# Router on un-normalised turned rows, and gathers by strided weights, in a hybrid block with a mixture of experts

## The edit

- The rows are turned without being normalised, in halves, the first ones between the last products of the output projection. The layer norm is folded: the router's weights are multiplied by `ln1_g` ahead of time, their column sums and the part of `ln1_b` are spread by one matmul, and each row's scale and shift are applied to the logits.
- The router's products go to four column tiles of 32 (`bank[32 * q:32 * q + 32]`), and a matmul with `pick` adds the four and turns them back.
- Only the normalised row (without gain and bias) is rounded into `h1hi` and `h1lo`, contiguously. The gather reads its weights from them with a step of four elements, and the copies out of PSUM apply gain and bias per channel, in two instructions for one.
- The layer norm's output, scaled by alpha, is made by GpSimd after the first gathers, for the first merge.
- The last rows' output projection is done by halves of the columns, and idle TensorE is filled with 3, 3, 22 and 10 spare transposes where there were 24.

```diff
-        rw = sb("rw", [P, KC, NG + NE])
+        rw = sb("rw", [P, KC, 32])
+        pick = sb("pick", [P, NG + NE])
+        spare = sb("spare", [P, 1])
+        rsum = sb("rsum", [P, 2, NG + NE])
+        rterm = sb("rterm", [P, 2, NG + NE])
+        gx = sb("gx", [P, 2, KC])
...
-            pool.wait_ge(s_lnp, 64)
+            pool.wait_ge(m_disp, 1)
+            pool.memset(comb[:, 1, :].bitcast(F32), 0.0).then_inc(m_acc, 2)
+            pool.memset(moe_r[:, moe_at[0] - 2 * D:moe_at[0]].bitcast(F32), 0.0).then_inc(m_ylo, 2)
+            pool.wait_ge(s_lnA, 1)
+            pool.wait_ge(m_wcur, 1)
+            pool.wait_ge(m_xgd, 2)
             for t in range(TB):
-                pool.wait_ge(s_zT, 2 * t + 2)
-                affine(t, work, ln1p, s_h1)
-            pool.wait_ge(m_disp, 1)
-            pool.memset(comb[:, 1, :].bitcast(F32), 0.0).then_inc(m_zero, 1)
-            pool.memset(moe_r[:, moe_at[0] - 2 * D:moe_at[0]].bitcast(F32), 0.0).then_inc(m_ylo, 2)
+                pool.wait_ge(s_z1, t + 1)
+                affine(t, acc, ln1p, s_acc)
...
+            act.wait_ge(s_lnp, 64)
+            act.activation(lflat, lflat, ACT.Copy, scale=ALPHA).then_inc(s_lnA, 1)
+
+            def turned_out(t, half):
+
+                act.wait_ge(s_yT, 2 * t + half + 1)
+                act.activation(yT[:, 4 * half:4 * half + 4, t * P:(t + 1) * P],
+                               bank[:, 2 * t + half, :].rearrange("p (k t) -> p k t", t=P), ACT.Copy)\
+                    .then_inc(s_yTo, 1)
+
+            def layer1(t):
+
+                act.wait_ge(s_nmr, t + 1)
+                act.wait_ge(s_yTo, 2 * t + 2)
+                act.activation(work[:, t, :], work[:, t, :], ACT.Identity, bias=mv[:, t, 5:6], scale=mv[:, t, 4:5])\
+                    .then_inc(s_z1, 1)
+
+            def layer1_rounded(t):
+
+                act.wait_ge(s_z1, t + 1)
+                act.activation(h1hi[:, t, :], work[:, t, :], ACT.Copy).then_inc(s_h1hi, 1)
+
+            act.activation(spare[:, :], ident[:, 0:1], ACT.Sqrt)
+            turned_out(0, 0)
+            turned_out(0, 1)
             root(0)
-            turned_rows(0, s_zT, 0, "ln1_g", "ln1_b", s_h1Ta)
+            layer1(0)
+            turned_out(1, 0)
+            turned_out(1, 1)
             root(1)
-            turned_rows(0, s_zT, 0, "ln1_g", "ln1_b", s_h1Ta, KC // 2)
-            turned_rows(1, s_zT, 0, "ln1_g", "ln1_b", s_h1Ta)
-            for t in range(TB):
-                act.wait_ge(s_h1, t + 1)
-                act.activation(part_rows(h1hi, t), by_rows(t), ACT.Copy).then_inc(s_h1hi, 1)
-            for t in range(TB):
-                act.activation(acc[:, t, :], work[:, t, :], ACT.Copy, scale=ALPHA).then_inc(m_acc, 1)
+            layer1_rounded(0)
+            layer1(1)
+            layer1_rounded(1)
             act.wait_ge(s_re, 1)
             act.activation(rt[:, 8, :, 0:2 * NG + 1], rt[:, 7, :, 0:2 * NG + 1], ACT.Exp).then_inc(s_rex, 1)
 
             def gathered(b):
 
-                return act.activation(xg[:, 2 * b:2 * b + 2, :].rearrange("p k s -> p (k s)"),
-                                      bank[:, 2 + b % 2, :], ACT.Copy)
+                for k in (2 * b, 2 * b + 1):
+                    last = act.activation(xg[:, k, :], bank[:, 2 + b % 2, (k % 2) * 2 * P:(k % 2 + 1) * 2 * P],
+                                          ACT.Identity, bias=gx[:, 1, k:k + 1], scale=gx[:, 0, k:k + 1])
+                return last
...
+            def turn_half(t, half):
+
+                pe.wait_ge(s_y1, 2 * t + half + 1)
+                for k in range(4 * half, 4 * half + 4):
+                    last = pe.transpose(bank[:, 2 * t + half, k % 4 * P:(k % 4 + 1) * P],
+                                        work[:, t, k * P:(k + 1) * P], ident[:, :])
+                last.then_inc(s_yT, 1)
+
+            def route(t, half):
+
+                pe.wait_ge(s_yTo, 2 * t + half + 1)
+                for q in range(4):
+                    k = 4 * half + q
+                    last = pe.matmul(bank[32 * q:32 * q + 32, 4 + t, 0:P], rw[:, k, :], yT[:, k, t * P:(t + 1) * P],
+                                     start=(half == 0), stop=(half == 1))
+                if half:
+                    last.then_inc(s_rp, 1)
+
+            for c in range(4, KC):
+                for j in range(2):
+                    out_part(c, 0, j)
+            for c in range(4, KC):
+                out_part(c, 1, 0)
+            pe.wait_ge(s_mixp, KC)
+            turn_half(0, 0)
+            turn_half(0, 1)
+            for c in range(4, KC):
+                out_part(c, 1, 1)
+            turn_half(1, 0)
+            route(0, 0)
+            route(0, 1)
+            turn_half(1, 1)
+            stay_warm(7, 3)
+            route(1, 0)
+            route(1, 1)
+            stay_warm(7, 3)
             for t in range(TB):
-                for c in range(4, KC):
-                    out_part(c, t)
-
-            turn_rows(s_z1, 2, s_zT)
-            for t in range(TB):
-                pe.wait_ge(s_h1Ta, t + 2)
-                if t:
-                    pe.wait_ge(s_h1Td, 1)
-                for k in range(KC):
-                    last = pe.matmul(bank[0:NG + NE, 4 + t, 0:P], rw[:, k, :], hT[:, k, t * P:(t + 1) * P],
-                                     start=(k == 0), stop=(k == KC - 1))
-                last.then_inc(s_rtT, 1)
-            for t in range(TB):
-                pe.wait_ge(s_rtTo, t + 1)
-                last = pe.transpose(bank[:, 6, t * 32:t * 32 + NG + NE], lgT[0:NG + NE, t * P:(t + 1) * P],
-                                    ident[0:NG + NE, 0:NG + NE])
+                pe.wait_ge(s_rpo, t + 1)
+                last = pe.matmul(bank[:, 6, 32 * t:32 * t + NG + NE], lgp[:, t, :], pick[:, :], start=True, stop=True)
             last.then_inc(s_rt, 1)
-            stay_warm(7, 24)
+            stay_warm(7, 22)
 
             pe.wait_ge(s_mask, 1)
             mask = rt[:, 12, :, :]
@@ -1251,6 +1309,7 @@
             pe.matmul(bank[:, 7, 0:NE], tri[:, 2 * P:3 * P], mask[:, 0, :], start=True, stop=False)
             pe.matmul(bank[:, 7, 0:NE], tri[:, 2 * P:3 * P], mask[:, 1, :], start=False, stop=True)\
                 .then_inc(s_tot, 1)
+            stay_warm(6, 10)
...
-                                             part[:, t, k * P:(k + 1) * P],
+                                             by_rows(part, t)[:, k // 4, k % 4, :],
...
-            pe.wait_ge(s_h1hi, TB)
-            pe.wait_ge(s_h1lo, TB)
-            gather(0)
-            gather(1)
+            for step in range(TB * 2):
+                t, part = divmod(step, 2)
+                pe.wait_ge((s_h1hi, s_h1lo)[part], t + 1)
+                for k in range(4):
+                    last = pe.matmul(bank[:, 2 + k // 2, (k % 2) * 2 * P:(k % 2 + 1) * 2 * P],
+                                     by_rows((h1hi, h1lo)[part], t)[:, k // 4, k % 4, :],
+                                     disp[:, t].rearrange("p e s -> p (e s)"),
+                                     start=(step == 0 and k % 2 == 0), stop=(step == 2 * TB - 1 and k % 2 == 1))
+                    if step == 2 * TB - 1 and k % 2:
+                        last.then_inc(m_xg, 1)
...
+            g1, b1 = (vcol[:, ROW[n]:ROW[n] + KC].unsqueeze(2).broadcast_to([P, KC, NG + NE]) for n in ("ln1_g", "ln1_b"))
+            rb1 = glu[:, :, :].rearrange("p c t -> p (c t)")[:, 0:KC * (NG + NE)].rearrange("p (k n) -> p k n", k=KC)
+            rw1 = rw[:, :, 0:NG + NE]
+            dve.wait_ge(s_small, 16 * 10)
+            dve.wait_ge(s_poolin, 1)
+            link(dve.tensor_tensor(rb1, rw1, b1, ALU.mult))
+            link(dve.tensor_tensor(rw1, rw1, g1, ALU.mult))
+            dve.tensor_reduce(rsum[:, 0, :], rw1.rearrange("p k n -> p n k"), AX.X, ALU.add)
+            link(dve.tensor_reduce(rsum[:, 1, :], rb1.rearrange("p k n -> p n k"), AX.X, ALU.add))
+            dve.wait_ge(s_idf, 1)
+            dve.tensor_reduce(pick[:, :], ident[:, :].rearrange("p (q n) -> p n q", q=4)[:, 0:NG + NE, :], AX.X,
+                              ALU.add).then_inc(s_rsum, 1)
...
+            def residual_stats(t, j):
+
+                dve.wait_ge(s_y1, 2 * t + j + 1)
+                half_stats(t, work[:, t, j * HALF:(j + 1) * HALF], j)
+
+            def scale_and_shift(t):
+
+                inverse_std(t)
+                dve.scalar_tensor_tensor(out=mv[:, t, 5:6], in0=mv[:, t, 0:1], scalar=-1.0, in1=mv[:, t, 4:5],
+                                         op0=ALU.mult, op1=ALU.mult).then_inc(s_nmr, 1)
+
+            def part_sums_out(t):
+
+                dve.wait_ge(s_rp, t + 1)
+                dve.tensor_copy(lgp[:, t, :], bank[:, 4 + t, 0:P]).then_inc(s_rpo, 1)
+
+            residual(0, 0)
+            residual(0, 1)
+            residual_stats(0, 0)
+            residual_stats(0, 1)
+            row_var(0, 2)
+            residual(1, 0)
+            residual_stats(1, 0)
+            scale_and_shift(0)
+            residual(1, 1)
+            residual_stats(1, 1)
```

(157 more changed lines are left out.)

## The computation

```python
def layer_norm(x, g, b):
    xf = x.astype(jnp.float32)
    mu = jnp.mean(xf, axis=-1, keepdims=True)
    var = jnp.mean(jnp.square(xf - mu), axis=-1, keepdims=True)
    return ((xf - mu) * lax.rsqrt(var + LN_EPS) * g + b).astype(x.dtype)

def hier_moe(x, rg, rg_b, re, re_b, wg, wu, wd):
    t = x.reshape(-1, D)
    pg = jax.nn.softmax((t @ rg).astype(jnp.float32) + rg_b, axis=-1)
    pg_top, g_idx = lax.top_k(pg, 1)
    le = ((t @ re).astype(jnp.float32) + re_b).reshape(-1, N_GROUPS, EXPERTS_PER_GROUP)
    le = jnp.take_along_axis(le, g_idx[:, :, None], axis=1)[:, 0]
    pe_top, e_idx = lax.top_k(jax.nn.softmax(le, axis=-1), TOP_K_INNER)
    pe_top = pe_top / jnp.sum(pe_top, axis=-1, keepdims=True)
    gate = pg_top * pe_top
    ...
    for e in range(N_EXPERTS):
        h = jax.nn.silu(t @ wg[e]) * (t @ wu[e])
        out = out + combine[:, e:e + 1] * (h @ wd[e]).astype(jnp.float32)
...
        mixed = jnp.sum(g * up, axis=2) @ w_out[l]
        h = layer_norm(DEEPNORM_ALPHA * h + mixed, ln1_g[l], ln1_b[l])
        moe = hier_moe(h, router_g[l], router_g_b[l], router_e[l], router_e_b[l],
                       expert_w_gate[l], expert_w_up[l], expert_w_down[l])
        h = layer_norm(DEEPNORM_ALPHA * h + moe, ln2_g[l], ln2_b[l])
```

## The kernel as it stood

| | before |
|---|---|
| median of three runs | 483.28 us |
| profiled execution, its own time | 484.37 us |
| its span | 482.6 us |
| TensorE busy | 453.7 us (94%) |
| VectorE busy | 251.5 us (52%) |
| ScalarE busy | 162.9 us (34%) |
| GpSimd busy | 57.2 us (12%) |
| mean granted TensorE clock | 0.975 |
| ScalarE's rounding of 1024 contiguous columns (L707) | 1056 ns mean |
| records of the gathers (L1260), one a product | 144 |
| moved by DMA | 140.89 MB, mean 292 GB/s |

### Its profile

One profiled execution on the slowest core, in us unless ns is written; L12 is line 12 of the kernel. 1 busy time (PEld: TensorE's weight loads), 2 busy tenths in 40 slices (PEclk: granted clock), 3 DMA queues, 4 the chain that ended last, 5 costly groups with the idle time before them and its releaser, 6 DMA issues.

```text
span 482.6 us, 6937 instructions
## 1 busy us (share of the span) xinstructions
PE 453.7 (94%) x2795; PEld 314.8 (65%) x2795; DVE 251.5 (52%) x508; ACT 162.9 (34%) x259; POOL 57.2 (12%) x63
## 2 busy tenths in 40 slices
PE   7999999999999999999769999999999999999880
PEld 6789999999999999988644334543444435443330
DVE  5069759988978668895581222222211313122247
ACT  4076475456564794530742000100022101101020
POOL 8845900000000000000810000000000000000000
PEclk9899999999999999999879999999999999999995
DMA  8991544543544458999806999999999999999912
GB/s 258 286 366 51 175 149 154 193 140 99 177 145 172 173 176 295 418 414 358 346 0 236 424 420 419 422 422 418 422 422 423 420 422 420 422 424 422 418 71 87
DMA packets 39147, 140.89 MB, mean 292 GB/s; under 512 B 6680, under 2 KB 10929, under 8 KB 26832
## 3 DMA queue, kind: packets, MB, share of 16 engines
q1 hardware_dynamic: 37856, 138.72, 73.6%
q10 hardware_dynamic: 752, 1.58, 0.9%
q0 software_dynamic: 512, 0.22, 0.3%
HBM read 139.46 MB, written 1.05 MB: 291 GB/s over the span
## 4 chain that ended last, share of the span: by engine, by line
PE 81%; DMA 8%; DVE 5%; SPq 5%; issue 1%; ACT 0%; DVEq 0%
PE bank L1074 19%; PE bank L1320 17%; PE bank L1345 10%; PE bank L984 6%; DMA ring<-in_expert_w_down_dram 6%; SPq L452 4%; PE bank L1211 4%; PE bank L955 4%; PE bank L1260 4%; PE bank L1199 4%; PE bank L1270 3%; DMA ring<-in_w_in_dram 2%; PE bank L1191 1%; PE bank L997 1%; PE bank L1009 1%; PE bank L1234 1%
## 5 line engine op out<-in xcount | busy, mean ns | idle before, releaser
L1320 PE MATMUL bank<-ring,gates 128*64 128x512 f32 x512 | 114.5, 599 | 2.5 <-DMA ring<-in_expert_w_up_dram 2.5
L1074 PE MATMUL bank<-rounded 128*128 128x256 f32 x768 | 95.0, 284 | 0.0
L1074 PEld LDWEIGHTS bank<-rounded 128*128 128x128 f32 x768 | 92.8, 192 | 0.8 <-issue 0.7
L1320 PEld LDWEIGHTS bank<-ring,gates 128*64 128x64 f32 x512 | 36.1, 138 | 72.1 <-issue 67.7
L1345 PE MATMUL bank<-ring,gates 128*64 128x512 f32 x256 | 57.8, 597 | 0.1
L1860 DVE SCALAR_TENSOR_TENSOR gates<-gates,bank 128x512 f32<-128x512 f32 x8 | 6.0, 748 | 78.5 <-PE bank L1320 78.5
L1493 DVE TENSOR_TENSOR rounded<-ring,rounded 128x1024 fp32r<-128x1024 f32 x32 | 37.0, 1218 | 11.1 <-ACT rounded L707 11.1
L1345 PEld LDWEIGHTS bank<-ring,gates 128*64 128x64 f32 x256 | 17.2, 136 | 33.6 <-issue 29.9
L1871 DVE TENSOR_TENSOR rounded<-bank,rounded 128x512 fp32r<-128x512 f32 x16 | 11.1, 691 | 52.1 <-ACT rounded L897 40.7
L707 ACT ACTIVATE rounded<-ring 128x1024 fp32r<-128x1024 f32 x32 | 31.2, 1056 | 4.2 <-PE bank L984 4.1
L984 PE MATMUL bank<-rounded 128*128 128x256 f32 x240 | 29.6, 284 | 0.0
(11 more groups left out here) (255 smaller groups left out, 549.6 us busy)
## 6 DMA issues: line engine op xcount, KB each, us to landing
ring<-in_expert_w_gate_dram SPq DMA_DIRECT2D x32, 1024.0 KB, 16.7
ring<-in_expert_w_up_dram SPq DMA_DIRECT2D x32, 1024.0 KB, 19.8
ring<-in_expert_w_down_dram SPq DMA_DIRECT2D x32, 1024.0 KB, 19.6
ring<-in_w_in_dram SPq DMA_DIRECT2D x10, 2048.0 KB, 7.8
ring<-in_w_branch_dram SPq DMA_DIRECT2D x2, 2048.0 KB, 8.2
ring<-in_w_out_dram SPq DMA_DIRECT2D x2, 2048.0 KB, 10.4
ring<-in_w_in_dram SPq DMA_DIRECT2D x3, 1024.0 KB, 14.2
ring<-in_w_in_dram SPq DMA_DIRECT2D x1, 1280.0 KB, 9.0
```

The lines of the kernel that those rows point to most:

```text
L1074: last = pe.matmul(bank[:, b, c * T:(c + 1) * T], w[wpart][:, k, at:at + P], hT_part[hpart][:, k, :], start=(k == 0 and hpart == wpart), s ...
L1320: last = pe.matmul(bank[CAP * e:CAP * e + CAP, part // 2, :], xg[:, FC * h + k, c:c + CAP], w[:, e, k * HALF:(k + 1) * HALF], start=(h == ...
```

## A guess before measuring

It took the router stage as bound by a serial chain through all engines while the weight stream stands still, with TensorE and DMA full later. Sum: 483.3 - 10 + 1.5 = 474.8 us, range 470.5 to 482.5.

## Measured

Run time went up by 0.86%.

The changed kernel takes 485.25 us, against 481.36 us of the kernel before in the same comparison: the ratio is 1.0086, 95% interval 1.0069 to 1.0103. It is slower by 3.9 us. The profiled executions differ less (spans of 483.6 and 482.6 us), because that of before, with 484.37 us, lay 3 us above its median. Far ahead of the router stage it had already fallen 1.9 us behind the trace of the changed kernel, so absolute times of the two can't be compared as they stand.

What follows compares the result with a forecast made beforehand.

Steps and rivals of the forecast that it cites:

- Where the stage is bound: Between output projection and experts: a serial chain through all engines, weight stream standing still; its loss moves the expert stage and end.
- The gain of the router stage, 10 us: Output projection to experts: 7.4 us on the way to the logits, 0.8 subtraction, 1.8 clock; together 10 us gained.
- the path to the logits: From the output projection's end to the first step on the logits: about 6 us instead of 13.4, 7.4 us gained.
- the second subtraction: Rest subtraction in the router stage, ahead of the first gather: becomes contiguous, about 0.8 us gained.
- The 1.8 us that the clock was to give back: Router stage and first gather (3.78 us, a late one 2.18), granted clock 0.82: shorter gaps give 1.8 us back.
- The price of the strided weight loads, 1.5 us: 128 loop gathers and the first 16 load weights with a stride of four: 1.5 us lost, as loads may hide.
- the strongest way to the other side: Gathers: strided loads don't hide, some 90 ns on each of 144 matmuls, 13 us, giving 486 us; slower had 0.13.
- The copies in halves with gain and bias, and the postponed scaled output, hide: Gathers and first merge: the doubled gather copies and the postponed scaled output should hide; no cost was counted.

## Afterwards

### Why the prediction was wrong

The prediction was 474.8 us, and faster; the kernel became slower, 485.25 us for 481.36. The main cause is the read of the gather's weights with a step of four float32 elements. In the expert loop it makes the weight load of each product 329 ns long instead of 192, and a group of 16 products 4.01 us instead of 2.18. There are eight such groups in the loop, where TensorE is full: 8 x 1.83 = 14.6 us more work. Before, TensorE was at times held up there by the weight stream, which hid 3.2 us of it (by difference), so from the restart of the stream to the end the profiled execution became only 11.4 us longer (238.2 us for 226.8). The shorter router stage gives 8.5 us. With contiguous reads put back, and nothing else changed (the gathered channels then stand in another order than the reference's), the kernel took 473.28 us; with strided reads and contiguous rounding alone in the kernel before, it took 492.24 us.

- **Where the stage is bound: right.** The claim was that the router stage is a serial chain during which the weight stream stands still, so that a shorter stage moves the whole expert loop. The first expert part ended at 245.40 us for 255.80, and the stream's next load was issued right behind it, at 245.44 us for 255.85. Of these 10.4 us, 1.9 us are an early lead of that execution: the output projection's weights were already asked for at 180.29 us for 182.23, after a stretch with a granted clock of 1.00 for 0.84.
- **The gain of the router stage, 10 us: 1.5 us too much.** Up to the first gather 8.2 us were counted (7.4 for the path to the logits, 0.8 for the second subtraction). From the load of the projection's weights to the first gather it was 56.7 us for 65.2, 8.5 us less. The path from the projection's end to the logits shrank by 9.8 us, but the projection became 1.6 us longer; the subtraction takes 1.13 us for 1.89 in the chain. The router's products in four column tiles took 0.65 and 0.85 us for the two row tiles, at a granted clock of 1.00, where the 32 records of before took 4.86 us at 0.74. The 1.8 us that the clock was to give back did not come: the first gather took 4.05 us for 3.78 with its strided loads, TensorE then waited 0.73 us for ScalarE's copies, and the first 16 expert products took 3.65 us for 4.64 (granted clock 1.00 for 0.78). From the first gather to the restart of the stream it is 8.5 us after the change for 8.4 before.
- **The price of the strided weight loads, 1.5 us: this step failed.** It was set at 10 ns a product, on the thought that the load hides behind a product of 256 columns. The records of neighbouring loads overlap (192 ns long, 123 ns apart), so a group's pace is its time divided by 16. Sixteen contiguous loads took 1.97 us, 123 ns each, level with their products (2.18 us for the 16); sixteen strided ones took 3.81 us, 238 ns each, and set the pace. Each product came 115 ns later: 128 x 115 ns = 14.7 us in the loop. The prediction named this as the strongest way to the other side, with 90 ns a product and 486 us. The kernel went that way. That 486 us is so close is partly luck, as a product cost more than 90 ns, but some of it filled waits for weights.
- **The price stood in the trace of before.** ScalarE's strided read of 1024 columns took 2.12 us where a contiguous one took 1.056: 1.04 ns more for each element. For 128 weights that is 133 ns, an estimate from those two durations, and the weight load became 329 - 192 = 137 ns longer. That the cause inside the two engines is the same isn't shown; the sizes agree.
- **The copies in halves with gain and bias, and the postponed scaled output, hide: right** within the uncertainty for the copies. With single copies, without gain and bias, the kernel took 484.9 us; the one visible wait for the copies is the 0.73 us above. GpSimd had finished the scaled output at about 260.2 us (its last instruction began at 257.80 us and took 2.35 us), and the first merge on VectorE began at 261.13 us, right behind VectorE's own instruction before it (260.47 us, 0.75 us long), so it did not wait for it; no run took that part away by itself.

With gathers whose weights were read at steps of 1, 2, 4 and 8 elements, a load took 189, 194, 329 and 337 ns. The Trainium skill, on the page "SBUF — State Buffer", section "Door 1: The DMA port swizzle", states that SBUF is read in lines of 16 bytes, and that at least two hits in a line are wanted for full bandwidth. The four loads here agree with that: two float32 to a line cost next to nothing, and one to a line is slow, whether the next weight lies 16 or 32 bytes on. The same note names 4 float32 as how far one can stride for free; if that is read as a step of four, the measured 329 ns contradict it.

The strided load took no longer at a lower clock. In the first gather of the changed kernel the clock was 0.58 on the mean (1.00 is the upper of its two levels, 2.4 GHz, and 0.50 the lower, 1.2 GHz), and its strided loads took as long as those of the loop at 1.00 (the window's busy time of PE, PEld, DVE, ACT and POOL, the clock, DMA share and GB/s; then the loads in ns, min/median/max):

```profile
236.97:241.00 4.03, 4.03 (x16) 3.85 (x16) 3.58 (x19) 0.32 (x1) 2.06 (x2) 0.58 0.43 183
```

```profile
L1339 PEld LDWEIGHTS bank<-rounded x16: 308/332/336, 237.0 to 240.5; 128*128 128x128 f32 x16
```

In sum, the profiled pair has 11.4 - 8.5 = 2.9 us more for the changed kernel once the early lead is left out; the medians differ by 3.9 us, and 1 us stays open. Of the 14.6 us in the loop the 3.2 us come by difference; 2.5 us of them are idle time of TensorE before the change, behind waits for expert weights that are gone after it. The same working holds for strided reads and contiguous rounding alone in the kernel before: 11.5 us more from the restart on (238.3 us for 226.8), 0.9 us less ahead of it, 10.6 us together, and 492.24 - 481.65 = 10.6 us by the medians. With contiguous reads in the changed kernel, the stage gave 9.2 us and the rest 0.5 us, 9.6 us together by the unrounded times, for 481.65 - 473.28 = 8.4 us by the medians; TensorE waited for expert weights again in the last pairs (2.0 us), as it did before the change. The 1.2 us between stay open. A variant with contiguous reads that computes the whole reference was not tried.

### What to carry to other kernels

Before a layout step is taken away from an engine that waits, look at who reads the layout, how often, and whether that reader has idle time: here 4 strided passes on ScalarE and VectorE, about 1 us each more, were traded for 144 strided weight loads on a TensorE that was full. The weight loads hid behind their products while they were no longer (1.97 us of loads under 2.18 us of products) and set the pace when they were (3.81 us), so compare the two per instruction, in the trace, before calling a load hidden. A strided read of the same step on another engine, if the trace has one, gives a first estimate of the price for each element. And before two traces are compared by absolute times, look at a mark that lies ahead of the change: here 1.9 us of an apparent gain of 10.4 us had arisen there.

### What the runs showed of the hardware

A float32 weight load of 128 columns takes 189 ns at a step of one, 194 at two, 329 at four and 337 at eight elements, at full granted clock. Sixteen gather products of 256 columns go from 2.18 to 4.01 us with a step of four. The strided load took 332 ns at a mean granted clock of 0.58 and 329 ns at 1.00. Four column tiles of 32 took the router's products from 4.86 us (32 records, granted clock 0.74) to 0.65 + 0.85 us (granted clock 1.00); how much of that is the clock was not separated.
